# Memory-query projection woven into the gMLP u-branch, memory attention into the v-branch

### What does this kernel compute?

```python
h = rms_norm(x, norm_mix[l])
proj = h @ w_in[l]
q, k, v, zg, qm, gate_logits = jnp.split(proj, SPLIT_IDX, axis=-1)
...
# chunked_gmlp(gelu(zg)): 4 groups of 128, chunks of 128 tokens
u, v = jnp.split(z, 2, axis=-1)
v = rms_norm(v, sgu_g)
mixed = jnp.einsum('gij,bcjgd->bcigd', w_s, vc) + b_s.T[None, None, :, :, None]
return u * mixed.reshape(B, S, GMLP_WIDTH)
...
# memory_attention: 4 heads of 128, 256 memory tokens
qm = rms_norm(qm.reshape(B, S, N_MEM_HEADS, HEAD_DIM), mq_g) * HEAD_DIM ** -0.5
s = jnp.einsum('bshd,bmhd->bhsm', qm, km).astype(jnp.float32)
p = jax.nn.softmax(s, axis=-1).astype(vm.dtype)
return jnp.einsum('bhsm,bmhd->bshd', p, vm).reshape(B, S, MEM_WIDTH)
```

### What does the change do?

The loop of the query projection gets a u-group in each turn, behind the norm and transposes of the tile before. Memory attention gets a hook, called after each unit, that does one step of the v-branch: the matmuls of one tile, then GELU, norm and mixing of the tile before. The attention units there use two banks for the scores and one each for the output and the sum of the exponentials, where there were three, two and two, and buffers of their own in SBUF; the v-branch's banks are moved too.

```diff
-    def attention(n_kt, qT_of, kT_of, v_of, out_of, units, sbank, obank, lbank):
+    def attention(n_kt, qT_of, kT_of, v_of, out_of, units, sbank, obank, lbank, after_unit=None, pt=pt, rl=rl):
...
             TT(out_of(u), PS(ob), rl.all(), ALU.mult)
+            if after_unit is not None:
+                after_unit(ui)
...
-    for tt in range(9):
-        if tt < 8:
-            p3_mm(tt)
-        if tt >= 1:
-            p3_post(tt - 1)
-    units = [(h, qt) for qt in range(2) for h in range(4)]
-    attention(2,
...
-              units, [0, 1, 2], [5, 6], [3, 4])
...
-    gi = 0
-    for j in range(4):
-        for t in range(2):
-            pb = gi % 2
-            for c in range(16):
-                MM(PS(pb), wzu[c, j * 128:(j + 1) * 128], hT[c, t * 512:(t + 1) * 512], c == 0, c == 15)
-            gelu(uT[j, t * 512:(t + 1) * 512], PS(pb), gi)
-            gi += 1
+    def p4_u(gi):
+        j, t = gi // 2, gi % 2
+        pb = gi % 2
+        for c in range(16):
+            MM(PS(pb), wzu[c, j * 128:(j + 1) * 128], hT[c, t * 512:(t + 1) * 512], c == 0, c == 15)
+        gelu(uT[j, t * 512:(t + 1) * 512], PS(pb), gi)
...
     def p4_mm(tt):
-        pb = 2 + (tt % 2)
+        pb = (2, 6)[tt % 2]
...
     def p4_post(tt, gi):
-        pb = 2 + (tt % 2)
+        pb = (2, 6)[tt % 2]
...
-        pm = 4 + (tt % 2)
+        pm = (4, 7)[tt % 2]
...
     for tt in range(9):
         if tt < 8:
+            p3_mm(tt)
+        if tt >= 1:
+            p3_post(tt - 1)
+        if tt < 8:
+            p4_u(tt)
+    pool_dma(wzv.all(), wzv_d, "w_zv")
+    vstate = [0]
+
+    def v_step(_ui=None):
+        tt = vstate[0]
+        if tt > 8:
+            return
+        if tt < 8:
             p4_mm(tt)
         if tt >= 1:
-            p4_post(tt - 1, gi)
-            gi += 1
+            p4_post(tt - 1, 8 + tt)
+        vstate[0] += 1
+
+    units = [(h, qt) for qt in range(2) for h in range(4)]
+    attention(2,
...
+              units, [0, 1], [5], [3], after_unit=v_step,
+              pt=[B(68 + i, [512], BF16) for i in range(3)], rl=B(72, [512], F32))
+    while vstate[0] <= 8:
+        v_step()
```

More of the change, by code:

```diff
@@ L649, in p3_post @@
              eng="act")
-    for tt in range(9):
-        if tt < 8:
-            p3_mm(tt)
-        if tt >= 1:
-            p3_post(tt - 1)
-    units = [(h, qt) for qt in range(2) for h in range(4)]
-    attention(2,
[L658 to L661, removed]
-              units, [0, 1, 2], [5, 6], [3, 4])
-    dump("memoT", memoT.all())
     wzv = B(140, [16, 512], BF16)
     uT = B(76, [4, 1024], F32)
-    pool_dma(wzv.all(), wzv_d, "w_zv")
     C1 = 0.044715
@@ L717, in build @@
         if tt < 8:
+            p3_mm(tt)
[10 more added lines that the diff above has]
+        if tt < 8:
             p4_mm(tt)
         if tt >= 1:
-            p4_post(tt - 1, gi)
-            gi += 1
+            p4_post(tt - 1, 8 + tt)
+        vstate[0] += 1
+    units = [(h, qt) for qt in range(2) for h in range(4)]
+    attention(2,
+              lambda u: qmT[u[0], u[1] * 512:(u[1] + 1) * 512],
+              lambda u, kt: kmT[u[0], kt * 128:(kt + 1) * 128],
+              lambda u, kt: vm[kt, u[0] * 128:(u[0] + 1) * 128],
+              lambda u: memoT[u[0], u[1] * 512:(u[1] + 1) * 512],
+              units, [0, 1], [5], [3], after_unit=v_step,
+              pt=[B(68 + i, [512], BF16) for i in range(3)], rl=B(72, [512], F32))
+    while vstate[0] <= 8:
+        v_step()
+    dump("memoT", memoT.all())
     dump("gmT", gmT.all())
```

### What does the profiler show before the change?

How to read it: one execution, slowest core, us unless ns; L and a number is a source line. 1 busy time by engine, 2 the same in 40 slices (tenths; PEclk the granted TensorE clock), 3 DMA queues, 4 the chain that set the end, 5 groups by cost and what they waited for, 6 DMA issues and landing times.

```text
span 2996.1 us, 34690 instructions; the slowest of 8 cores (2959.2 to 2996.1 us)
## 1 busy us (share of the span) xinstructions
PE 2685.2 (90%) x12264; PEld 1203.5 (40%) x12264; DVE 799.8 (27%) x1284; ACT 1102.8 (37%) x1723; POOL 39.9 (1%) x79
## 2 busy tenths in 40 slices
PE   1899965589999999976599999988999999999998
PEld 0344432234444444422244444433344444444444
DVE  1345555611001110136422222213321221221221
ACT  1566642278898889832411111111110100100100
POOL 0000000000000000000000000000000000000000
PEclk9999986889999999988799999999899999999999
DMA  9466653020000000002233443363233433443342
GB/s 206 84 127 130 131 123 99 0 57 1 1 1 1 1 1 1 1 8 54 41 64 63 82 85 67 74 175 78 57 63 78 85 74 67 85 85 62 79 104 93
DMA packets 29782, 201.37 MB, mean 67 GB/s; under 512 B 2352, under 2 KB 10672, under 8 KB 19504
## 3 DMA queue, kind: packets, MB, share of 16 engines
q0 software_dynamic: 10800, 157.46, 27.0%
q1 hardware_dynamic: 18816, 41.71, 4.3%
HBM read 348.22 MB, written 8.39 MB: 119 GB/s over the span
## 4 chain that ended last, share of the span: by engine, by line
PE 81%; DVE 8%; ACT 5%; DMA 3%; issue 3%; DVEq 0%; ACTq 0%; SPq 0%
PE bank L287 80%; ACT arena L301 4%; DVE arena L304 4%; DVE arena L325 2%; DMA arena<-memT 2%; DMA arena<-xT_own 2%; DVE arena L321 1%; DVE arena L328 1%; PE bank L291 1%; ACT L301 0%; DVEq L159 0%; DVE arena L315 0%; ACTq L159 0%; SPq L281 0%; SPq L159 0%
## 5 line engine op out<-in xcount | busy, mean ns | idle before, releaser
L287 PE MATMUL bank<-arena 128*128 128x512 bf16 (+2 forms) x12032 | 2670.0, 384 | 207.7 <-ACT arena L301 128.9
L287 PEld LDWEIGHTS bank<-arena 128*128 128x128 bf16 (+1 forms) x12032 | 1187.3, 100 | 1676.8 <-issue 351.3
L301 ACT ACTIVATE arena<-bank 128x512 bf16<-128x512 f32 (+3 forms) x1334 | 787.1, 596 | 1345.2 <-PE bank L287 1207.4
L304 DVE TENSOR_TENSOR arena<-arena 128x512 bf16<-128x512 f32 (+4 forms) x572 | 328.7, 578 | 399.2 <-ACT arena L301 348.5
L304 DVE TENSOR_TENSOR arena<-arena,bank 128x512 f32<-128x512 f32 x288 | 197.8, 688 | 807.4 <-PE bank L287 760.7
L301 ACT ACTIVATE arena<-arena 128x2048 bf16<-128x2048 bf16 (+6 forms) x280 | 239.2, 882 | 282.0 <-DVE arena L304 82.4
L325 DVE RECIPROCAL arena<-bank 128x512 f32<-128x512 f32 (+1 forms) x40 | 83.5, 2088 | 720.5 <-PE bank L287 719.4
L291 PE MATMUL bank<-arena 128*128 128x128 bf16 x232 | 22.9, 251 | 95.5 <-DVE arena L304 95.5
L301 ACT ACTIVATE arena<-bank,arena 128x512 f32<-128x512 f32 (+1 forms) x87 | 53.3, 669 | 48.7 <-PE bank L287 44.7
L328 DVE TENSOR_REDUCE arena<-arena 128x4 f32<-128x512 f32 (+2 forms) x76 | 46.8, 616 | 77.2 <-ACT arena L301 73.3
L301 ACT ACT_TABLE_LOAD x22 | 28.2, 1283 | 100.0 <-DMA arena<-memT 52.4
(11 more groups left out here) (15 smaller groups left out, 12.5 us busy)
## 6 DMA issues: line engine op xcount, KB each, us to landing
arena<-xT_all POOLq DMA_DIRECT2D x16, 2048.0 KB, 13.6
arena<-wp POOLq DMA_DIRECT2D x16, 2048.0 KB, 12.6
arena<-wup POOLq DMA_DIRECT2D x16, 2048.0 KB, 12.4
arena<-wdn POOLq DMA_DIRECT2D x16, 2048.0 KB, 12.8
arena<-xT_own SPq DMA_DIRECT2D x4, 2048.0 KB, 14.6
arena<-wout POOLq DMA_DIRECT2D x4, 2048.0 KB, 13.3
arena<-xT_own SPq DMA_DIRECT2D x8, 1024.0 KB, 23.1
outT<-arena SPq DMA_DIRECT2D x4, 2048.0 KB, 7.4
```

The source lines that it names most:

```text
L287: P.add("pe", lambda e: e.matmul(out.ap, lhsT=lhsT.ap, rhs=rhs.ap, start=start, stop=stop), reads=[lhsT, rhs], writes=[out])
L301: P.add("act", lambda e: e.activation(out=out.ap, in_=in_.ap, func=func, **kw), reads=rds, writes=[out])
L304: P.add(eng, lambda e: e.tensor_tensor(out=out.ap, in0=in0.ap, in1=in1.ap, op=op), reads=[in0, in1], writes=[out])
```

### How fast was the old version?

| what | value |
|---|---|
| time, median of 2 | 2986.99 us (2986.26 to 2987.71) |
| profiled execution: its own time | 2997.64 us |
| its span, slowest core (core 6) | 2996.1 us |
| spans of the 8 cores | 2959.2 to 2996.1 us |
| PE busy | 2685.2 us (90%) |
| ACT busy | 1102.8 us (37%) |
| DVE busy | 799.8 us (27%) |
| chain that ended last, PE share | 81% |
| mean granted TensorE clock, core 6 | 0.953 |
| memory-query projection | 1292.4 to 1352.4 us |
| memory attention | 1352.4 to 1389 us |
| u-branch | 1389 to 1420 us |
| v-branch | from 1420 us, its first mixing matmuls end at 1436.2 |

### Faster or slower?

Change in run time: +2.4%.

| what | before | after |
|---|---|---|
| ratio of the times, 95% interval | 1 | 1.0236 (1.0222 to 1.0249) |
| in us, from 2986.99 | | +70.5 (66.3 to 74.4) |
| profiled execution: its own time | 2997.64 us | 3062.11 us |
| its span, slowest core | 2996.1 us | 3060.6 us (core 5) |
| spans of the 8 cores | 2959.2 to 2996.1 us | 3028.1 to 3060.6 us |

The kernel became slower. Its median over all executions, 3114.18 us, is not the number to read: it holds executions in which one die ran at a lower clock, and these are left out of the ratio. The last two lines place the loss: on the slowest core the stretch that the change rewrites grew by 67.3 us, and what follows it is as long as it was. (The loss of 70.5 us comes from the ratio; 67.3 lies within its interval.)

What follows compares the result with a forecast made beforehand. All but the u-branch were taken as bound by a chain through ACT and DVE, not PE. Losses of 32 us in the first loop and 19 in the second, about +50, gave 3036 us, range 3012 to 3056.

Steps and rivals of the forecast that it cites:

- This closes a circle: Both new loops: stages wait for each other through the engines' list order; first loop loses 32 us, second 19 us.
- A turn of the second loop at 17.6 us: Attention with v-branch: scores through mixing in one chain, 17.6 us against 4.3 + 10.65 before; loop 142 against 123.
- A turn of the first loop at 14.8 us: Query projection with u-groups: u-matmuls, GELU and norm in one chain, 14.8 us; loop 123 against 60 + 31.
- the forecast of 50: Both loops together: about +50 us, all on the path, giving 3036 us.
- The GELU's 3.8: First loop: GELU up to Sigmoid with its table load 3.2 us, and a Square of 0.6 before it.
- The norm, 5.9 us: First loop: the norm from its Squares to the last transpose takes 5.9 us once the copy is taken off.
- The u-matmuls, 4.8 us at a clock of 0.8: First loop: u-matmuls, 3.6 us at full clock, take some 4.8 at the 0.8 a half-idle PE gets.
- The baseline of 215 us: The four stages and v-branch before the change: 60 + 36.6 + 31 us and some 87 us, 215 in all.
- It is over 3050 if the clock falls to half through both loops: Both loops: at half clock the u-matmuls take 6.9 us and the kernel is over 3050 us.
- The way to 2970: Both loops: circles don't bind, turns cost only ACT and DVE work, some 10 and 14 us; about 2970 us.

### Why was the prediction wrong?

The main cause: the change chained stages that had run one after the other into two loops in which each turn is one closed chain. In the first, the u-matmuls stand on TensorE behind the transposes, the transposes need a norm that stands on ScalarE behind the GELU, and the GELU needs the u-matmuls. In the second, attention's scores stand on TensorE behind the mixing matmuls of the v-branch's step before, and these come at the end of that step's GELU and norm, which stand behind attention's reciprocal on VectorE. The first loop took 138.3 us where the two stages apart had taken 91, the second 142 where its two had taken 122. With the first loop alone the stretch of the four stages was 47.3 us longer than before, with the second alone 19.2, with both 67.3. With only the u-matmuls moved ahead of the transposes, and ScalarE's list unchanged, the first loop took 103.2 us: the place of each turn's 16 matmuls on one engine's list is worth 35 of the 67 us. The banks that attention lost are not in the cause as far as the rows of the second loop show (no wait in its turn is for one), but no run gave them back with that loop woven.

- **"This closes a circle", in both loops: right.** The forecast said slower, by this mechanism, and the runs bear it out. Moving the u-matmuls took 35 us away; moving the mixing matmuls behind the next unit's attention matmuls took 14 off the second loop, in one execution. But a loss of over 2%, which is what came, had a chance of only 0.28, and a time within 2% had 0.71.
- **A turn of the second loop at 17.6 us, the loop at 142: right.** Measured 17.7 and 141.9. All three of its table loads (for Exp, Sigmoid and Sqrt) were counted.
- **A turn of the first loop at 14.8 us (u-matmuls 4.8, GELU 3.8, norm and transposes 5.9): wrong, and this is the step that failed.** It measured 16.9, and seven turns make 15 of the 17 us by which the stretch's loss of 67 exceeded the forecast of 50. The terms as written add up to 14.5 and not 14.8, and 3.6 us of matmuls at a clock of 0.8 are 4.5 and not 4.8; both slips happened to bring the sum nearer to the measured turn. The GELU's 3.8 was right. Two terms of the sum were too small:
  - *The norm, 5.9 us, from Squares to the end of the transposes.* It measured 7.3 (1335.89 to 1343.21). The number came from the projection by itself, where no load stood between VectorE's sum and Sqrt, because nothing but Square, Sqrt and Copy ran on ScalarE. Woven with the GELU, Sigmoid throws Sqrt's table out in every turn: 1.28 us each time. The forecast counted Sigmoid's load and not Sqrt's. The rest of the difference is 0.2 us of transposes at a lower clock. With Sigmoid replaced by Copy, both loads went and the turn fell to 13.6. The Trainium skill's page "ScalarE: Activation LUTs", in "Table sets: the hidden batching unit", says that tables are loaded as named sets, that sigmoid and sqrt belong to different ones, and that calls should be batched by set; by that rule, the trace agrees, with 43 loads against 22.
  - *The u-matmuls, 4.8 us at a clock of 0.8.* They took 5.6. The clock in the first loop was 0.75, and a mean clock flatters the matmuls that matter. Those in the circle come straight after PE's wait of 7.2 us. In the turn that starts at 1325.84, the granted clock was 0.50, the lower level of 1.2 GHz, over the first 4.65 us, and then 1.00. So some ten of the 16 u-matmuls ran at 1.2 GHz, the rest of them and all query matmuls behind them, which are off the chain, at 2.4. The Trainium skill's page "TensorE: Matmul & The Clock Gate", in "HAM oscillation — how this bites in real kernels", describes the same pattern of a wait in each tile (there for a DMA) after which the matmuls start slow; the rows here agree.

The rows for the two terms. Before, Sqrt in the projection by itself, with no load ahead of it:

```profile
1321.81 0.68 ACT L301 ACTIVATE arena<-arena 128x2 f32<-128x2 f32 x2 [1.14 <-DVE arena L328]
```

After, two windows of one turn of the first loop; the granted clock is the number behind the busy times, 0.50 and then 1.00:

```profile
1325.84:1330.49 4.65, 4.65 (x14) 1.85 (x15) 0.00 (x0) 0.60 (x1) 0.00 (x0) 0.50 0.00 0
1330.49:1335.40 4.91, 4.91 (x23) 2.07 (x21) 1.12 (x2) 1.93 (x3) 0.00 (x0) 1.00 0.00 0
```

- **The baseline of 215 us: small error.** The stretch was 212.9.
- **"It is over 3050 if the clock falls to half through both loops": over 3050, but not by that way.** The mean clock was 0.75 and 0.68, not half, and the u-matmuls took 5.6 us and not 6.9. The missed load gives 9 us over seven turns, the slower u-matmuls 6. The range ended at 3056, and 2986.99 x 1.0236 is 3057.5.
- **The way to 2970, circles that don't bind: not seen.** Even with PE's order mended the first loop was 103.2 us against 91. Its chain then still held 14 more table loads, 18 us; no run took both away.

What the 67 us are made of can't be told as a sum of parts. The 21 extra table loads are 26.9 us at 1.283 each, and in the rows read the next operation waits for them. But the effects overlap: in the first loop, moving the u-matmuls took 35 us away and dropping two loads a turn took 23, together 58, where the loop had lost only 47. The two weren't taken away together, and how much each is worth without the other stays open.

### What carries over to other kernels?

When two stages are woven together, write down each engine's new list and go once round: if one stage's operation stands behind the other stage's on one engine, and the other way round on another engine, the turn is the sum of both chains and not the longer one. Put the matmuls that need nothing (here the u-group) ahead of those that wait for a chain (here the transposes). And count table loads anew for the woven order: a duration taken from a stage that runs alone doesn't hold the reload that its new neighbour causes.

### What did the runs show of the hardware that was not expected?

- A table load cost its own 1.283 us and hardly more: with Sigmoid replaced by Copy in the u-branch there were 15 loads fewer and the stretch was 23.4 us shorter, 4 to 5 us of it from faster u-matmuls, so about 1.25 us a load. In the rows the next activation starts 0.01 to 0.02 us after a load. With the second loop's mixing matmuls moved behind the next unit's matmuls, Exp's load started (1482.06) 0.03 us after Sqrt's operation had ended. The Trainium skill's page "ScalarE: Activation LUTs", in "What ACT_TABLE_LOAD costs", gives 2.66 us for a switch, with a drain of 1.38; no such drain shows here, neither behind a wait nor behind another activation, and the measurement decides.
- Doing the query matmuls twice, 128 matmuls more in PE's waits of the first loop, cost nothing that could be measured in the kernel's time (1.0232 against 1.0236). The same turn took 14.5, 16.2 or 17.1 us on different cores and turns, by the clock at which its first matmuls ran. On one core the same wait of 3.76 us was followed by a turn at 1.00 throughout and then by one that was at 0.58 over its first 4 us.
